# Two-layer Mamba, attention and MoE network: down matmuls of an expert pair by column half, last norm in four passes, bias turns and first attention slab elsewhere

## What was changed

- Down matmuls: all of column half 0 first, then half 1 (before: alternating inside each step of the contraction). A new semaphore, down_first, tells the end of half 0, and ScalarE's eviction of half 0 waits for it.
- Last pair of each layer: the combine of half 0 stands after half of half 1's matmuls; VectorE takes the norm's statistics by column half, right behind the adds.
- Last norm: h = (yacc - mean) * weight, then h * rstd + bias, both on VectorE, two passes for each block of 128 tokens; before, there were a normalise, a multiply and an add, with GpSimd doing the last two of block 1.
- First attention slab: ScalarE writes its four high chunks around the eviction of half 1 in the last pair of layer 0; GpSimd takes three low chunks before that norm's rstd and the fourth behind the normalise.
- Bias: its skewed load is issued while the Mamba output weights are split; four of the turns stand in the first norm, four after the logits of layer 0, in the place of matmuls that only kept the engine busy. Before, all eight stood behind layer 0's experts.

```diff
                 for _ in range(n):
                     mm(bank[b][:, :], ident, cst[:, C_RW:C_RW + 512], start=True, stop=True)
 
-            def normed(n, idle=(0, 0)):
+            def turn_bias(first, first_bank):
+
+                pe.wait_ge(tb_in, 16)
+                for i in range(first, first + 4):
+                    if i >= 2:
+                        pe.wait_ge(att["bias"], i - 1)
+                    mm(bank[first_bank + i % 2][:, :], cst[:, C_REV:C_REV + P], bias[:, 2 * i:2 * i + 2, :], start=True,
+                       stop=True).then_inc(att["rev"], 1)
+
+            def normed(n):
 
                 for t in range(TB):
-                    keep_clock(idle[t], 4 - t_bank(n - 1))
+                    if t == 1 and n == 1:
+                        turn_bias(0, 4)
+                    if t == 1 and n == 3:
+                        keep_clock(3, 0)
                     pe.wait_ge(xn_ready, (n - 1) * TB + t + 1)
                     for k in range(KD):
                         c = (k % 2) * S + t * P
@@ -629,27 +641,36 @@
                 if following:
                     gather(m, 1, q + 2)
                 pe.wait_ge(m["hidT"], q + 1)
-                for k in range(4):
-                    for c in range(2):
+
+                def combine(c):
+
+                    if c == 0:
+                        pe.wait_ge(m["selT"], q + 1)
+                    pe.wait_ge(m["y_high"], q * 2 + (c + 1))
+                    pe.wait_ge(m["y_low"], q * 2 + (c + 1))
+                    cc = slice(c * 512, (c + 1) * 512)
+                    for t, _, b in COMBINE[2 * c:2 * c + 2]:
+                        mm(bank[b][:, :], selT[:, t * P:(t + 1) * P], y_high[:, cc], start=True, stop=False)
+                        mm(bank[b][:, :], selT[:, t * P:(t + 1) * P], y_low[:, cc], start=False,
+                           stop=True).then_inc(m["comb"], 1)
+
+                for c in range(2):
+                    for k in range(4):
                         for e in range(2):
                             if k == 0 and c == 0:
                                 filled(pe, base + 4 + e, q if before is None else before + q)
                             last = mm(bank[5 + c][64 * e:64 * e + 64, :], hidT[:, k, 64 * e:64 * e + 64],
-                                      tall(base + 4 + e)[:, k, c * 512:(c + 1) * 512], start=k == 0, stop=k == 3,
-                                      skip_group_check=True)
+                                      tall(base + 4 + e)[:, k, c * 512:(c + 1) * 512], start=k == 0, stop=k == 3)
                             if k == 3 and c == 1:
                                 last.then_inc(w_used, 1)
+                        if c and k == 1 and not following:
+                            combine(0)
+                    if c == 0:
+                        last.then_inc(m["down_first"], 1)
                 if following:
                     gate(L, base, q + 1, before)
-                pe.wait_ge(m["selT"], q + 1)
-                for i, (t, c, b) in enumerate(COMBINE):
-                    if i % 2 == 0:
-                        pe.wait_ge(m["y_high"], q * 2 + (c + 1))
-                        pe.wait_ge(m["y_low"], q * 2 + (c + 1))
-                    cc = slice(c * 512, (c + 1) * 512)
-                    mm(bank[b][:, :], selT[:, t * P:(t + 1) * P], y_high[:, cc], start=True, stop=False)
-                    mm(bank[b][:, :], selT[:, t * P:(t + 1) * P], y_low[:, cc], start=False,
-                       stop=True).then_inc(m["comb"], 1)
+                    combine(0)
+                combine(1)
                 if following:
                     up(L, base, q + 1, before)
 
@@ -661,7 +682,10 @@
                         last = mm(bank[0][:, t * 36:(t + 1) * 36], hT[:, k, t * P:(t + 1) * P], cst[:, c:c + 36],
                                   start=k == 0, stop=k == KD - 1)
                 last.then_inc(m["logit"], 1)
-                keep_clock(3, 6)
+                if L == 0:
+                    turn_bias(4, 6)
+                else:
+                    keep_clock(3, 6)
                 pe.wait_ge(m["mask"], L + 1)
                 mask = rt[:, 0:TB * E].rearrange("p (t e) -> p t e", t=TB)
 
@@ -683,6 +707,7 @@
                 mm(bank[5][:, 0:1], stri, active, start=True, stop=True).then_inc(m["place"], 1)
 
                 pe.wait_ge(m["table"], L + 1)
+                pe.wait_ge(att["bias"], 8)
                 for a in range(2):
                     for t in range(TB):
                         c = (a * TB + t) * P
@@ -706,16 +731,9 @@
                 expert_pair(L, base, further, before, False)
                 return further + 1
 
-            normed(1, (0, 3))
+            normed(1)
             pairs0 = experts(0, J_MOE0, None)
 
-            pe.wait_ge(tb_in, 16)
-            pe.wait_ge(moe[0]["added"], pairs0 * 4 + 1)
-            for i in range(8):
-                if i >= 2:
-                    pe.wait_ge(att["bias"], i - 1)
-                mm(bank[i % 2][:, :], cst[:, C_REV:C_REV + P], bias[:, 2 * i:2 * i + 2, :], start=True,
-                   stop=True).then_inc(att["rev"], 1)
             normed(2)
 
             def project(u):
@@ -813,7 +831,7 @@
                     o_block(k, (t,))
                 pe.drain().then_inc(mix_mm, 1)
             pe.drain().then_inc(w_used, 2)
-            normed(3, (0, 3))
+            normed(3)
...
@@ -854,45 +872,45 @@
             for i in (1, 2):
                 for c in range(4):
                     low_chunk(pool, nc.gpsimd, piece_low, J_OUT + 2 * i, c)
+                if i == 1:
+                    pool.wait_ge(tb_out, 16)
+                    pool.wait_ge(y_ready, G)
+                    skewed = bass.AP(tensor=toeplitz_rows.tensor, offset=toeplitz_rows.offset,
+                                     ap=[[1, P], [384, AH], [1, S]])
+                    pool.dma_start(bias[:, :, :], skewed).then_inc(tb_in, 16)
             pairs0 = [None]
 
-            def low_chunks(first, end):
-
-                for i in range(first, end):
-                    for c in range(4):
-                        low_chunk(pool, nc.gpsimd, piece_low, J_ATT + 2 * i, c, pairs0[0])
+            def low_chunks(chunks):
+
+                for i in chunks:
+                    low_chunk(pool, nc.gpsimd, piece_low, J_ATT + 2 * (i // 4), i % 4, pairs0[0])
 
             for n, st in enumerate((lnst, lnst, lnst2, lnst)):
                 if n == 1:
                     pool.wait_ge(moe[0]["route"], 1)
                     pairs0[0] = further_pairs(pool, 0) + 1
-                    low_chunks(0, 1)
-
+
+                if n == 1:
+                    low_chunks(range(3))
                 for t in range(TB):
                     pool.wait_ge(var_ready, G + TB * n + t + 1)
                     rs = st[:, 28 + t:29 + t]
                     T(rs, rs, minus_half[:, 0:1], ALU.pow).then_inc(rstd_ready, 1)
...
                 if n == 1:
-                    low_chunks(1, 7)
-
+                    pool.wait_ge(xn_ready, TB * n + 2)
+                    low_chunks(range(3, 4))
+                if n == 1:
+                    low_chunks(range(4, 28))
+
+                if n == 3:
+                    break
                 pool.wait_ge(ln_in, 32 * (n + 1))
-                if n < 3:
-                    pool.wait_ge(hT_mm, 4 * (n + 1))
-                else:
-                    pool.wait_ge(xn_ready, TB * 3 + 2)
+                pool.wait_ge(hT_mm, 4 * (n + 1))
                 for t in range(TB):
-                    if n < 3 or t == 1:
-                        T(h[:, t, :], h[:, t, :], lnw[:, 0, :], ALU.mult).then_inc(pool_c, 1)
-                        pool.wait_ge(pool_c, 2 + TB * n + (t if n < 3 else 0))
-                        last = T(h[:, t, :], h[:, t, :], lnw[:, 1, :], ALU.add)
-                last.then_inc(h_ready if n < 3 else h_final[1], 1)
+                    T(h[:, t, :], h[:, t, :], lnw[:, 0, :], ALU.mult).then_inc(pool_c, 1)
+                    pool.wait_ge(pool_c, 2 + TB * n + t)
+                    last = T(h[:, t, :], h[:, t, :], lnw[:, 1, :], ALU.add)
+                last.then_inc(h_ready, 1)
 
         @block.scalar
         def _(act):
...
+                split_next = not following and base == J_MOE0
...
-                consumed(act, base, q, before, 6)
                 for c in range(2):
+                    if c == 1 and split_next:
+                        for chunk in (0, 1):
+                            high_chunk(act, J_ATT, chunk, q + 1)
+                    if c == 0:
+                        act.wait_ge(m["down_first"], q + 1)
+                    else:
+                        consumed(act, base, q, before, 6)
                     A(y_high[:, c * 512:(c + 1) * 512], bank[5 + c][:, :], ACT.Copy,
                       scale=slot_gate[:, 0:1]).then_inc(m["y_high"], 1)
+                if split_next:
+                    for chunk in (2, 3):
+                        high_chunk(act, J_ATT, chunk, q + 1)
 
...
```

(128 more changed lines are left out.)

## The computation

```python
def layer_norm(x, g, b):
    xf = x.astype(jnp.float32)
    mu = jnp.mean(xf, -1, keepdims=True)
    var = jnp.mean(jnp.square(xf - mu), -1, keepdims=True)
    return ((xf - mu) * lax.rsqrt(var + LN_EPS) * g.astype(jnp.float32) + b.astype(jnp.float32)).astype(x.dtype)

def hier_moe(h, group_w, group_b, expert_w, expert_b, gate_w, up_w, down_w):
    ...
    for g in range(MOE_GROUPS):
        hid = jax.nn.silu(jnp.einsum('nd,edf->nef', t, gate_w[g])) * jnp.einsum('nd,edf->nef', t, up_w[g])
        out = out + jnp.einsum('nef,efd->nd', hid * gates[:, g, :, None].astype(hid.dtype), down_w[g])
    return out.reshape(bsz, s, d).astype(h.dtype)

def reference(...):
    ...
        h = layer_norm(DN_ALPHA * h + mix, ln_g[i, 0], ln_b[i, 0])
        ffn = hier_moe(h, moe_group_w[i], moe_group_b[i], moe_expert_w[i], moe_expert_b[i],
                       moe_gate_w[i], moe_up_w[i], moe_down_w[i])
        h = layer_norm(DN_ALPHA * h + ffn, ln_g[i, 1], ln_b[i, 1])
    return h
```

## Baseline

| | us |
| --- | --- |
| time, median of 3 runs (1323.99 to 1326.39) | 1325.91 |
| profiled execution's own time | 1322.74 |
| its span in the trace | 1320.9 |
| TensorE busy in the span (95%) | 1248.8 |
| VectorE busy (35%) | 458.3 |
| ScalarE busy (25%) | 326.6 |
| GpSimd busy (17%) | 230.6 |

### One profiled run, no edit

How to read it: one execution, slowest core, us unless ns; L and a number is a source line. 1 busy time by engine, 2 the same in 40 slices (tenths; PEclk the granted TensorE clock), 3 DMA queues, 4 the chain that set the end, 5 groups by cost and what they waited for, 6 DMA issues and landing times.

```text
span 1320.9 us, 17126 instructions
## 1 busy us (share of the span) xinstructions
PE 1248.8 (95%) x6624; PEld 751.5 (57%) x6624; DVE 458.3 (35%) x978; ACT 326.6 (25%) x529; POOL 230.6 (17%) x116
## 2 busy tenths in 40 slices
PE   6898989999999999999999899998999999999994
PEld 6897777655444454544444387866544554444452
DVE  3753674532222222222222324454222222222224
ACT  4674446111111111111111355440211111111100
POOL 1364558210000000000000386413000000000002
PEclk9998999989999999999999999998999999999997
DMA  9331115949999999999999633056699999999991
GB/s 362 157 121 64 65 64 193 357 170 429 428 429 429 429 429 429 428 429 429 429 429 429 284 125 131 26 209 276 248 429 429 429 429 428 428 429 429 429 428 73
DMA packets 32948, 422.09 MB, mean 320 GB/s; under 512 B 3424, under 2 KB 5616, under 8 KB 7824
## 3 DMA queue, kind: packets, MB, share of 16 engines
q1 hardware_dynamic: 30736, 414.04, 75.1%
q10 hardware_dynamic: 1616, 5.43, 1.2%
q0 software_dynamic: 560, 2.12, 0.5%
HBM read 420.51 MB, written 1.07 MB: 319 GB/s over the span
## 4 chain that ended last, share of the span: by engine, by line
PE 43%; issue 39%; DVE 6%; POOL 4%; PEld 3%; ACT 2%; DMA 1%; PEldq 1%; POOLq 0%; DVEq 0%; SPq 0%; ACTq 0%
PE bank L600 15%; PE bank L637 7%; PE bank L590 4%; PE bank L420 4%; PE bank L741 4%; POOL split_ring L374 3%; PEld bank L547 2%; PE bank L739 2%; DVE arena L1244 1%; PEld bank L804 1%; PE bank L650 1%; PE bank L661 1%; DMA ring<-in_in_w 1%; PE bank L651 1%; DVE arena L1210 1%
## 5 line engine op out<-in xcount | busy, mean ns | idle before, releaser
L600 PE MATMUL bank<-ring,arena 128*64 128x512 f32 x1856 | 442.2, 594 | 0.0
L600 PEld LDWEIGHTS bank<-ring,arena 128*64 128x64 f32 x1856 | 169.3, 137 | 252.5 <-issue 225.0
L374 POOL TENSOR_TENSOR split_ring<-ring,split_ring 128x1024 fp32r<-128x1024 f32 x56 | 142.5, 2576 | 540.4 <-ACT split_ring L367 540.4
L637 PE MATMUL bank<-ring,arena 128*64 128x512 f32 x928 | 206.3, 595 | 1.7 <-DVE arena L1363 1.7
L637 PEld LDWEIGHTS bank<-ring,arena 128*64 128x64 f32 x928 | 65.6, 137 | 120.6 <-issue 116.9
L1376 DVE TENSOR_TENSOR arena<-arena,bank 128x512 f32<-128x512 f32 x116 | 71.9, 682 | 162.4 <-PE bank L651 162.4
L590 PE MATMUL bank<-arena 128*128 128x128 f32 x928 | 116.7, 280 | 2.8 <-DVE arena L1439 2.8
L590 PEld LDWEIGHTS bank<-arena 128*128 128x128 f32 x928 | 109.7, 194 | 2.9 <-issue 2.9
L1371 DVE SCALAR_TENSOR_TENSOR split_arena<-bank,arena,split_arena 128x512 fp32r<-128x512 f32 x58 | 40.9, 747 | 174.4 <-ACT split_arena L1048 174.4
L1048 ACT ACTIVATE split_arena<-bank,arena 128x512 fp32r<-128x512 f32 x58 | 36.7, 683 | 251.2 <-PE bank L637 251.2
L1359 DVE TENSOR_TENSOR arena<-arena,bank 128x512 f32<-128x512 f32 x29 | 20.0, 690 | 197.1 <-PE bank L600 197.1
(11 more groups left out here) (259 smaller groups left out, 1227.5 us busy)
## 6 DMA issues: line engine op xcount, KB each, us to landing
ring<-in_gate_w SPq DMA_DIRECT2D x58, 2048.0 KB, 18.0
ring<-in_up_w SPq DMA_DIRECT2D x58, 2048.0 KB, 18.1
ring<-in_down_w SPq DMA_DIRECT2D x58, 2048.0 KB, 15.3
ring<-in_in_w SPq DMA_DIRECT2D x9, 2048.0 KB, 15.6
ring<-in_out_w SPq DMA_DIRECT2D x4, 2048.0 KB, 8.6
ring<-in_kv_w SPq DMA_DIRECT2D x4, 2048.0 KB, 8.1
ring<-in_q_w SPq DMA_DIRECT2D x2, 2048.0 KB, 10.5
ring<-in_o_w SPq DMA_DIRECT2D x2, 2048.0 KB, 7.8
```

Of the source, the lines that this page charges most:

```text
L374: unit.tensor_tensor(split_ring[:, j % RING, here], ring[:, j % RING, here], split_ring[:, (j + 1) % RING, here], ALU.subtract).then_inc(d ...
L600: last = mm(bank[out_bank][64 * e:64 * e + 64, :], exT[:, k, 64 * e:64 * e + 64], wide(base + first + e)[:, k, :], start=k == 0, stop=k == ...
L637: last = mm(bank[5 + c][64 * e:64 * e + 64, :], hidT[:, k, 64 * e:64 * e + 64], tall(base + 4 + e)[:, k, c * 512:(c + 1) * 512], start=k = ...
```

## A guess before measuring

The prediction took both expert loops to be bound by DMA near its ceiling of 429 GB/s, leaving three serial stretches. Their terms, 4.9 + 5.2 - 0.7 = 9.4 us gained, led to 1316.5 us, range 1313.5 to 1320.0.

## Measured

Faster: a run takes 0.58% less time than it did.

The changed kernel took 1318.15 us (median of 5 runs, 1314.81 to 1320.76), the kernel before 1326.39 beside it (1323.99 to 1327.52): ratio 0.9942, 95% interval 0.9924 to 0.996, about 7.7 us less. In a second comparison (12 runs against 23) it took 1318.88 against 1323.80, ratio 0.9954 (0.994 to 0.9969), 6.1 us less by the ratio and 4.9 by the medians. The profiled execution took 1318.15, its span is 1316.2.

The account below looks back on a forecast made before the run.

Parts of the forecast that it names:

- the end: After layer 1's last down matmuls: half 0 handled under half 1 and four VectorE norm passes gain 4.9 us.
- the entry into attention: Between layer 0's experts and attention: normalise ends near 751.5 instead of 756.77, second loop starts sooner; gain 5.2 us.
- a loss of 0.7 ahead of the first experts: Before the first expert loop: later bias turns wait for ScalarE's copy and ranking follows them; loss about 0.7 us.
- The rival: Expert pairs: consecutive down matmuls into one bank cost 0.8 us more in each of 29, 1340 us; chance of slower 0.03.

## Afterwards

### Why the prediction was right, and in which term it was not

The forecast was 1316.5 us (1313.5 to 1320.0), a gain of 9.4 us in three terms: 4.9 from the end, 5.2 from the entry into attention, and a loss of 0.7 ahead of the first experts. Measured were 1318.15 us, 7.7 less than before (ratio 0.9942, 0.9924 to 0.996), and, in a second comparison, 6.1 less (0.9954, 0.994 to 0.9969). Faster, to which the forecast gave 0.92, holds in both, by about half a per cent, and the time was within the range. But the main cause was one term and not two, and that the time fell within the range is in part luck: from the same start, the end's 4.9 alone give 1321.0, above the range. The forecast started from 1325.91, a median of 3 runs; the kernel before later measured 1323.8 over 23 and over 26 runs.

**The main cause is the end of the kernel.** With the end alone put back as it was (the order by halves stayed), the kernel took 0.9999 of before (0.9984 to 1.0014); with all but the new end and the order by halves put back, 0.9968 (0.9952 to 0.9985). From the last down matmuls to the end the traces show 27.6 us before and 22.9 to 23.0 with the new end, 4.7 for the 4.9 forecast. Two causes make it up. The larger is the last norm: from the second variance to the last pass 8.6 us became 5.1, with four VectorE passes of 1.28 us instead of a chain in which GpSimd needed 3.2 us for each of two passes and VectorE's add beside it took 3.25 where its multiply took 1.22. The forecast priced the passes at 1.25 and was off by little. The smaller is that the second variance comes 1.15 us earlier. The forecast put that down to half 0 being combined, added and partly summed under the matmuls of half 1. But the kernel before with the order by halves alone, where nothing is combined under half 1, has 1.0 of it already, since half 0 is evicted under half 1. The early combine and sums gave only 0.2 more, for the combine held half 1 back by 1.3 us and not by the 0.9 forecast.

**The term that failed is the entry into attention.** The step was that a normalise done 5.2 us earlier starts the projections, and with them the second loop, that much earlier. The normalise did end earlier, by 4.5 us counted from the last down matmuls. But the first attention scores came after 49.8 us, and after 49.2 with the old entry put back beside the new end. From the same start to the first gate matmul of layer 1 it was 194.2 us before, 194.1 with the old entry put back, and 194.8 and 196.6 in two traces of the change: in no trace did the change alone start the second loop earlier, though the routing ahead of it ran at different clocks. The forecast stopped at the normalise and didn't follow the chain to the next matmuls. Against the kernel with the old entry put back, the changed one starts its transposes 4.3 us earlier; 1.1 of that is gone by the first projection, and 3.9 more in the 92 matmuls behind the projections' first four, which take 15.4 us with their stop instead of 11.5. Two things gave the gain back:

- Two engines met in the other order. With the first slab split ahead of time, GpSimd begins the second slab 0.2 us before the last of VectorE's four subtractions for aT_low, the low part of the activations that the projections read in their third pass; each subtracts two SBUF operands. That one took 2.853 us, the others 0.684, and TensorE stood for 2.29 us at the third pass of the first projection. With GpSimd held until they were done, all four took at most 0.687 and the entry fell to 47.2 us. In the kernel before, the subtraction began 0.01 us ahead of GpSimd's chunk; it took 0.684, GpSimd's chunk 2.93, and TensorE didn't stop. The Trainium skill says in "SBUF — State Buffer", section "Who interferes with whom", that a VectorE instruction with two SBUF inputs contends with a GpSimd instruction that reads SBUF, and that the order of issue decides which of the two is blocked. The traces agree, in both orders: in the changed kernel the last subtraction starts at 757.57, after GpSimd's at 757.37, and ends 0.55 us behind that one's end (757.37 + 2.50).
- The bias turns were counted as work that goes. They had also kept TensorE busy. Without them it stood for 4.05 us, the granted clock from 748 to 752 us was 0.50 (1.2 GHz of the two levels 1.2 and 2.4), and 16 transposes took 3.68 us instead of 1.98, partly in waiting for the second normalise. The 80 matmuls behind the stop took 11.41 us, with the clock at 0.65 from 760 to 764 us. With GpSimd's wait and four idle matmuls in the place of the turns the clock was 1.0 around the transposes, those 80 matmuls took 9.92 us, and the entry 45.8. That the stop itself lowered the clock behind it isn't shown: 0.66 stands at the same place in the trace of before, which has no stop. Over whole timed runs the mean granted clock points the same way: 0.974 with the change (12 runs), 0.977 before (23) and with the old entry put back (12), 0.979 with the wait and the idle matmuls (9). The Trainium skill says in "TensorE: Matmul & The Clock Gate", section "What's actually happening", that the clock is set by how busy TensorE has been of late; the rows around the transposes agree, with 0.50 behind an idle stretch and 1.0 without one.

**The trace of before made the entry look longer than it is.** It has 51.0 us there, of which 92 matmuls of the first slab's projections took 12.82; the old entry in two other kernels took 49.2, with those matmuls at 11.54 and 11.55. From 760 to 764 us the granted clock is 0.66 in the trace of before. A gain read off one trace can hold a bad stretch of clock that comes and goes.

**The loss ahead of the first experts did not come.** The turns of the bias were forecast to delay ranking by 0.7 us. From the first transposes to the first gate matmul it was 29.92 us before and after: ranking waits for VectorE's mask, which ends behind the last turn.

**The rival, an order of down matmuls that costs time in each pair, is out.** The kernel before with that order alone measured 1.0007 (0.9993 to 1.002), and both loops took the same within 0.4 us in all traces. The loops move their weights at 427 to 430 GB/s in nearly every slice of the page, before and after.

What stays open is how the measured 6 to 8 us divide. Against the second comparison, putting the end back costs 3.5 us by the medians and 6.0 by the ratios, while the traces show 3.7 for it; putting the entry back costs 1.2 and 1.9, while the traces show nothing. The intervals are about 2 us either way. The traces make the entry worth 3.4 us once both losses are mended (45.8 for 49.2); the times don't show that, with 0.9945 (0.9927 to 0.9963) for the wait and the idle matmuls together.

### What to carry to other kernels

When a serial stretch is shortened, follow it to the next work of the engine that bounds, and look for what now runs at the same time: here an earlier GpSimd chunk met a VectorE operation on two SBUF operands and gave back 2.3 of 4.5 us. Which of the two pays can hang on 0.2 us of order. A final norm that bounces between two engines is worth trying on one engine in few passes: here that took 3.5 us off. Work put among the matmuls that everything waits for delays them as well: the combine of half 0 brought 0.2 us beyond what the order by halves gave. Work that is moved out of a wait may have kept TensorE's clock up, so the clock row of that stretch is to be read first.

### What the hardware showed that was not expected

The same code at the same place runs at different granted clocks from one execution to another. The 32 gather matmuls ahead of layer 1's first experts took 3.81 us in the trace of before, 5.44 in the changed kernel and 6.59 in its second run, at granted clocks of 1.00, 0.68 and 0.56, and the eight profiled runs are up to 6 us apart before any changed line is reached (205.0 to 211.0 us). Two traces of this kernel can't be compared by their spans for an effect of that size; the stage and the ratio with its interval can.
